# Transposes by DMA instead of TensorE in the first group of a two-layer hybrid decoder step

### Which function is being tuned?

```python
D_MODEL = 1024; BATCH = 16; SEQ = 2048; DEPTH = 2; DEC_BATCH = 128; DEC_SEQ = 8
HEAD_DIM = 64; N_HEADS = 8; KV_HEADS = 2; WINDOW = 128; D_FF = 2816
...
def token_mixer(x, ...):
    h = x @ w_in
    q, k, v, gu, gv, sb, sc, sh = jnp.split(h, offs, axis=-1)
    attn = swa_attend(qb, kk, vv, key_valid, sinks)    # 512 wide, blocks of 128 queries
    gv = layer_norm(gv, gmlp_ln_g, gmlp_ln_b)
    gm = gu * (tril(ws) @ gv + gmlp_bs)                # by chunks of 128 rows
    scv = sb * causal_dwconv(sc * sh, mixconv_w)
    gates = jax.nn.sigmoid(x @ w_gate + b_gate).reshape(B, T, N_BRANCH, D_MODEL)
    merged = (gates[:, :, 0] * (attn @ p_attn) + gates[:, :, 1] * (gm @ p_gmlp)
              + gates[:, :, 2] * (scv @ p_conv))
    return merged @ w_o
...
for l in range(DEPTH):
    x = layer_norm(ALPHA * x + token_mixer(x, ...), ln1_g[l], ln1_b[l])
    up = causal_dwconv(x @ w_up, conv_w) + conv_b
    a, g = jnp.split(up, [D_FF], axis=-1)
    x = layer_norm(ALPHA * x + (jax.nn.silu(g) * a) @ w_down, ln2_g[l], ln2_b[l])
```

### What was edited?

In group 0 the attention outputs of the eight prompt tiles (both layers), the first four x tiles behind each output projection and the first six behind layer 0's second down projection are transposed by DMAs from SyncE's queue, as in the later groups. The attention outputs go to `ar` in place of `tb` before they are transposed. TensorE's transposes of them, ScalarE's copies and the wait of VectorE for the transpose two tiles before go away. The sample's attention output is not transposed in either kernel.

```diff
@@ -227,12 +227,11 @@
 
     def at(self, g, t):
 
-        return self.tb[:, 8 + t % 2, :] if g == 0 else self.ar[:, 20 + t // 2, (t % 2) * 512:(t % 2) * 512 + 512]
+        return self.ar[:, 20 + t // 2, (t % 2) * 512:(t % 2) * 512 + 512]
 
     def at_here(self, g, l, t):
 
-        s = ("atr", g, l, t)
-        return self.sg("act_at").at(s) if g == 0 else self.dm("atd%d" % t).at(s)
+        return self.dm("atd%d" % t).at(("atr", g, l, t))
 
     def new(self, e, waits):
 
@@ -337,7 +336,7 @@
 
     def by_dma(self, g, which, t):
 
-        return g > 0 and t < (4 if which == 1 else 6)
+        return t < (4 if which == 1 else 6)
 
     def xT_here(self, g, l, which, t0, n):
 
@@ -862,20 +861,6 @@
                                      lhsT=self.vc[q // 8][:, q % 8, lo:hi], rhs=P[:, gI, q * 32:(q + 1) * 32],
                                      start=False, stop=(q == 15))
                 r.then_inc(*sg("pe_pv").up(s))
-            elif k == "atr" and s[1] == 0:
-                _, g, l, t = s
-                b, before = self.take(s, 1, ("act_at", s))
-                for w in self.new("pe", [dm("ident").at("ident")]):
-                    e.wait_ge(*w)
-                for w in self.new("pe", before):
-                    e.wait_ge(*w)
-                for w in self.new("pe", [sg("dve_at").at(("pv", g, l, t))]):
-                    e.wait_ge(*w)
-                pb = ps[:, b, :].bitcast(BF16)
-                at = self.at(g, t)
-                for c in range(4):
-                    r = e.transpose(pb[:, c * 128:(c + 1) * 128], at[:, c * 128:(c + 1) * 128], self.identb[:])
-                r.then_inc(*sg("pe_atr").up(s))
             elif k == "wo":
                 _, g, l, t = s
                 b, before = self.take(s, 2, ("dve_res", s))
@@ -992,12 +977,6 @@
                     n = self.att_set(g, t) + ci * 2
                     e.activation(self.tb[:, n:n + 2, :].rearrange("p a b -> p (a b)"), self.pss(self.bank[u], 1024), AF.Exp,
                                  scale=0.125).then_inc(*sg("act_exp").up(u))
-            elif k == "atr" and s[1] == 0:
-                _, g, l, t = s
-                e.wait_ge(*sg("pe_atr").at(s))
-                pb = ps[:, self.bank[s], :].bitcast(BF16)
-                e.copy(self.ar[:, 0:4, t * 128:(t + 1) * 128], pb[:, 0:512].rearrange("p (c t) -> p c t", c=4)
-                       ).then_inc(*sg("act_at").up(s))
             elif k == "gv":
                 e.wait_ge(*sg("dve_gst").at(s))
                 st = self.gvst[:, s[3] % 4, :]
@@ -1222,8 +1201,6 @@
                 sc = self.att_s[:, t % 4, :]
                 pv = ps[:, b:b + 2, 0:260].rearrange("p g (h d) -> p g h d", h=4)
                 e.wait_ge(*sg("pe_pv").at(s))
-                if t >= 2 and g == 0:
-                    e.wait_ge(*sg("pe_atr").at(("atr", g, l, t - 2)))
                 e.tensor_tensor(sc[:, 0:8].rearrange("p (g h) -> p g h", g=2).unsqueeze(3), pv[:, :, :, 64:65],
                                 self.esink[:, l, :].rearrange("p (g h) -> p g h", g=2).unsqueeze(3), ALU.add
                                 ).then_inc(*sg("dve_den").up(s))
@@ -1596,7 +1573,7 @@
                 _, g, l, which, t = s
                 e.wait_ge(*sg("dve_ln").at(("lnm", g, l, 0, t) if which else ("lnm", g, l - 1, 1, t)))
                 e.dma_start_transpose(out=self.xT[:, :, t * 128:(t + 1) * 128], in_=self.y16(which, t)).then_inc(*dm("xd%d" % t).up(s))
-            elif k == "atr" and s[1] > 0:
+            elif k == "atr":
                 _, g, l, t = s
                 e.wait_ge(*sg("dve_at").at(("pv", g, l, t)))
                 e.dma_start_transpose(out=self.ar[:, 0:4, t * 128:(t + 1) * 128], in_=self.at(g, t)).then_inc(*dm("atd%d" % t).up(s))
```

### What did one profiled run look like?

How to read it: one execution, slowest core, us unless ns; L and a number is a source line. 1 busy time by engine, 2 the same in 40 slices (tenths; PEclk the granted TensorE clock), 3 DMA queues, 4 the chain that set the end, 5 groups by cost and what they waited for, 6 DMA issues and landing times.

```text
span 4111.4 us, 65522 instructions; the slowest of 8 cores (4100.7 to 4111.4 us)
## 1 busy us (share of the span) xinstructions
PE 3998.2 (97%) x21318; PEld 1910.6 (46%) x21728; DVE 2615.1 (64%) x3279; ACT 1729.0 (42%) x3118; POOL 1010.2 (25%) x1411
## 2 busy tenths in 40 slices
PE   6999999999999999999999999999999999999998
PEld 3454455554444444444444444444444444444444
DVE  3747576567666576656576475674856656775657
ACT  2227464236442254424443264532734235442444
POOL 0004432006310054201530033220521005420243
PEclk9999999999999999999999999999999999999999
DMA  9667655675673322233343232222325232222321
GB/s 175 155 148 146 150 126 121 128 150 137 158 198 100 110 93 80 69 107 111 98 109 122 80 115 98 67 80 101 106 76 154 89 121 75 86 69 89 110 95 57
DMA packets 178846, 458.10 MB, mean 111 GB/s; under 512 B 83344, under 2 KB 98960, under 8 KB 155408
## 3 DMA queue, kind: packets, MB, share of 16 engines
q0 software_dynamic: 63136, 296.01, 27.7%
q1 hardware_dynamic: 100112, 86.57, 8.4%
q10 hardware_dynamic: 15264, 71.31, 4.5%
HBM read 426.93 MB, written 95.62 MB: 127 GB/s over the span
## 4 chain that ended last, share of the span: by engine, by line
PE 86%; DVE 6%; issue 4%; DMA 3%; ACT 1%; DVEq 0%; POOL 0%; another core or an unknown queue 0%; ACTq 0%; POOLq 0%
PE ps L698 57%; PE ps L909 15%; PE ps L728 8%; PE ps L750 2%; PE ps L890 2%; DVE x_tok L1411 2%; DVE x_tok L1159 2%; DMA xT<-xpT 1%; DMA wr<-wpk 1%; DMA wr<-wscr 1%; PE ps L740 1%; PE ps L832 1%; PE ps L785 0%; PE ps L665 0%; PE ps L764 0%
## 5 line engine op out<-in xcount | busy, mean ns | idle before, releaser
L698 PE MATMUL ps<-xT,wr 128*128 128x512 bf16 (+1 forms) x12549 | 2592.4, 362 | 63.5 <-DMA wr<-wpk 19.9
L698 PEld LDWEIGHTS ps<-xT,wr 128*128 128x128 bf16 x12816 | 1194.0, 98 | 1391.0 <-issue 81.3
L1055 ACT ACTIVATE tw<-ps,prm 128x1024 f32<-128x1024 f32 (+1 forms) x460 | 462.0, 1006 | 510.8 <-PE ps L698 502.6
L1432 DVE SCALAR_TENSOR_TENSOR tw<-ps,prm,tw 128x1023 f32<-128x1023 f32 (+1 forms) x460 | 473.7, 1030 | 274.5 <-ACT upc L1075 119.9
L909 PE MATMUL ps<-ar 128*128 128x512 bf16 x2845 | 626.9, 379 | 3.1
L1025 ACT ACTIVATE tb<-ps,prm 128x1024 bf16<-128x1024 f32 (+1 forms) x200 | 216.2, 1081 | 701.3 <-PE ps L698 701.2
L1434 DVE SCALAR_TENSOR_TENSOR tw<-ps,prm,tw 128x1022 f32<-128x1022 f32 (+1 forms) x460 | 474.5, 1031 | 49.4 <-DVE tw L1432 1.8
L1496 POOL DMA_DIRECT2D wr<-wscr x198 | 110.9, 560 | 1471.8 <-PE ps L728 707.6
L1549 POOL TENSOR_TENSOR ar<-tw 128x1024 bf16<-128x1024 f32 (+1 forms) x230 | 425.7, 1851 | 179.8 <-ACT tw L1086 174.6
L909 PEld LDWEIGHTS ps<-ar 128*128 128x128 bf16 x2904 | 283.8, 98 | 341.7 <-issue 0.8
L1372 DVE TENSOR_TENSOR tw<-ps,tb 128x1024 f32<-128x1024 f32 (+1 forms) x136 | 158.1, 1162 | 372.9 <-PE ps L728 372.5
(11 more groups left out here) (136 smaller groups left out, 2838.1 us busy)
## 6 DMA issues: line engine op xcount, KB each, us to landing
wr<-wscr POOLq DMA_DIRECT2D x108, 1024.0 KB, 5.2
wr<-wscr POOLq DMA_DIRECT2D x72, 768.0 KB, 4.5
wr<-wpk POOLq DMA_DIRECT2D x36, 1024.0 KB, 11.5
wscr<-wr ACTq DMA_DIRECT2D x36, 1024.0 KB, 5.4
wr<-wpk POOLq DMA_DIRECT2D x24, 768.0 KB, 9.4
wscr<-wr ACTq DMA_DIRECT2D x24, 768.0 KB, 8.5
ar<-wdscr POOLq DMA_DIRECT2D x12, 1536.0 KB, 8.6
x_tok<-xp SPq DMA_DIRECT2D x32, 512.0 KB, 5.5
```

What stands on the lines that cost most here:

```text
L698: r = e.matmul(ps[:, b + h // 512, 0:m], lhsT=W[:, kc, c0:c0 + 128], rhs=self.xT[:, kc, t0 + h:t0 + h + m], start=(kc == 0), stop=(kc == 7))
L1055: e.activation(c, P, AF.Identity, bias=self.p_fcb(l, col), scale=self.p_fcw(l, 2, col)).then_inc(*sg("act_up").up(s))
L1432: e.scalar_tensor_tensor(c[:, 1:n], P[:, 0:n - 1], w1, c[:, 1:n], ALU.mult, ALU.add).then_inc(*sg("dve_tap1").up(s))
```

### How long did it take before?

| what | value |
|---|---|
| time, median of 3 | 4110.65 us (4109.4 to 4113.06) |
| the profiled execution | 4112.96 us, span of its slowest core 4111.4 us |
| spans of the 8 cores | 4100.7 to 4111.4 us, granted clock 0.995 to 0.996 |
| busy: TensorE, VectorE, ScalarE, GpSimd | 97%, 64%, 42%, 25% |
| TensorE transposes of x up to 1150 us (L665) | 216 of 128x128, 8 a tile |
| TensorE transposes of attention outputs (L877) | 64 of 128x128, 4 a tile |
| pace of a tile in the output projection at 325 us | 3.90 us |
| DMA transposes of later groups, issue to landing, min/median/max | attention 2.4/3.2/6.3 us, x 3.0/3.1/5.2 us |
| DMA share of 16 engines' time up to 1150 us | weights in 41.1%, write-back 14.3%, SyncE's queue 9.5% |
| 64 KB loads of state in group 0, issue to landing | 8.4 us |
| last two attention outputs of the second mixer | VectorE ends them at about 733 us; their first matmul in the merge starts at 745.17 us |

### What was expected?

TensorE, busy 97% of the span, was taken to set the time. Gains of 2.7 + 0.4 + 2 less 0.5 us of stall gave 4.6 us faster: 4106 us, range 4098 to 4113.

### What happened to the run time?

Change in run time: +1.4%.

The changed kernel took 1.0135 times as long as the one before, with a 95% interval of 1.0100 to 1.0169: 41 to 69 us more than 4110.65 us, where 4106 us was forecast. The profiled execution took 4178.38 us.

A forecast was written before the change was run, and what follows sets the result against it.

The forecast's parts named there:

- the price of a DMA transpose in the first group: In group 0, transposes landing in 3.2 us, at most 6.3, as in later groups, cause no stall, or about 0.5 us.
- The strongest way to slower: At the first merge, x loads behind the last attention transpose meet weight loads; TensorE stalls some 15 us: 4121 us; slower 0.12.
- The seam behind the down projection: There six tiles of eight transposes leave TensorE, 0.45 us each, while VectorE has idle time: 2.7 us gained.
- VectorE's pace behind the output projection: There VectorE's 4.03 us a tile, slower than TensorE's 3.90, leaves 0.4 us gain of 3.6 us of slots.
- Attention outputs: In the mixers 16 x 4 transposes leave TensorE, some 4 us, partly swallowed by its VectorE wait: 2 us gained, both layers.

### Why was the prediction wrong?

**The main cause.** The changed kernel is slower by 1.35% because TensorE stands still behind both output projections of the first group, 21.8 to 53.8 us in all on the eight cores (median 39 us, and the median span of the cores grew by 39 us), waiting for x tiles that DMAs transpose. With these two seams alone put back on TensorE the loss was gone (4103.3 us by the median core, where the kernel before took 4104.5). With the up loads held until the tiles had landed, the waits fell to 9.1 to 11.7 us and the time to 1.0026 times the kernel before. With the down load held until they had landed, TensorE waited for a tile on no core, but the kernel took 15.3 us more than the kernel before, and on four cores its waits for weights were 13.5 to 23.4 us longer than with the seams on TensorE. So of a median wait of 39 us about 10 are left with the down load alone, and the other 29 need both loads. The same was seen in the later groups, which transpose by DMA already: with their down load made as slow as the first group's the time did not change, and with their up loads slow as well TensorE waited for transposed x up to 27.1 us in all on a core. The slowest core lost more than the median one, by longer waits (53.8 us) and by some 15 us at a lower clock ahead of the first seam, whose cause is not known.

The Trainium skill, page "DMA: Bandwidth & Descriptors", section "Queues, rings and completion order", says that each DMA engine goes round the queues that have work for it and changes over at packets. The counts of 342 to 343, and 449 to 449 with the up loads held, agree.

**The step that failed: the price of a DMA transpose in the first group.** The prediction took landings of 3.2 us, at most 6.3, from the later groups and added that small loads took some 8 us in the first. It expected no stall, or about 0.5 us, and asked only whether the attention outputs came in time. At the seams behind the output projection the longest landing on each core was 20.8 to 48.8 us, and TensorE waited 21.8 to 53.8 us. The trace of the kernel before already held what was needed (DMAs with their time to landing, first those of the first group, then one of the later groups, and the issue ahead of the first seam):

```profile
ar<-wdk POOLq DMA_DIRECT2D x4, 2816.0 KB, 30.3
...
ar<-wdscr POOLq DMA_DIRECT2D x4, 1280.0 KB, 11.2
...
309.12 1.09 POOL L1506 DMA_DIRECT2D ar<-wdk  x1
```

A load of 2816 KB with 30.3 us to landing is issued as the output projection starts, and is in flight beside the four tiles. The later groups load the same weights in two parts of 7.3 to 13.8 us, so that only their first tile or two can meet them. A landing read in one stage was carried to another with other traffic.

**The strongest way to slower was the right kind in the wrong place.** It named transposes that land late among weight loads, and gave 4121 us, but put them at the end of the mixer and gave the blame to the loads of x. There TensorE waited for a transpose once, on one core, for 1.7 us. The bulk load that mattered stood in the trace's list of DMAs.

**The seam behind the down projection: right.** Six tiles at 0.45 us were to give 2.7 us. With that part alone the kernel was 3.5 us faster (4101.0 against 4104.5 us, median core). TensorE paces that seam, and it has slack for late tiles: on core 5 of that kernel a landing took up to 13.3 us beside the last loads of up weights and the write-back of down weights, but these were over by about 593 us, and TensorE first needed a tile at 605.98 us.

**VectorE's pace behind the output projection: right and of no use.** It was forecast that VectorE's 4.03 us a tile would stay and leave only 0.4 us to be won from TensorE's 3.6 us of slots. The pace stayed, at 4.02 us, so little could be won from the start. A place where an engine has slack is a poor place to unload it.

**Attention outputs: sign wrong.** 2 us were to be won and 2.3 us were lost (4103.3 us with them, 4101.0 us without, the rest equal; 1.5 us by the mean of the four cores). The trace of the kernel with them shows a wait in each mixer that the other does not have, 4.1 and 4.2 us, for VectorE's normalization of the sample's attention output, while some short waits are gone: on four cores TensorE's waits for VectorE and ScalarE in the two mixers sum to 18.0 to 19.9 us with them and 14.1 to 15.2 us without. That is about 4 us more and uses up the 4 us of slots that the transposes left. Where the rest of the loss arises is not shown. In the changed kernel the 16 transposes no longer take a PSUM bank each, and the banks are dealt to the one that has been out longest, so that all users behind them get other banks. A matmul that now draws the bank of the sample's output has to wait for it. That this is the reason for the wait is read from the code and the wait's releaser; no run kept the old order of banks with the DMA transposes.

**What stays open.** On core 7, from 357 to 377 us, 1325 packets of the transposes took 87% of the 16 engines' time, 0.21 us each, while the engines moved 21 to 66 GB/s. On core 0, from 338 to 343 us, such a packet took 0.027 us (1990 of them, 68%). One for one with the load does not explain this, nor does anything in core 7's own queues. Cores 1, 4 and 6 have a like stretch, and these four cores waited 25.8 to 37.9 us at the first seam where the other four waited 5.7 to 21.0. So a part of the stall, on the slowest cores above all, has a cause that is not known. With the up loads held until the tiles had landed, no seam waited more than 6.4 us on any core.

### What carries over to other kernels?

Before work moves to a DMA, list the loads in flight at that very moment with their times to landing, and take the price from a stage with the same traffic.

### What did the runs show of the hardware?

- Two queues on the same DMA engines got equal numbers of packets, not of bytes: 0.70 MB against 0.09 MB in 5 us for 342 and 343 packets.
- A DMA transpose can hold the queue that issues it. On core 7 one issue took 24.3 us in place of 1.2, so SyncE's later DMAs stood behind it too: the four transposes held the queue from 333.44 to 378.24 us, and its next DMA was issued at 378.33.
- After a stall the clock charges more. On core 0 the granted clock was 0.50 (1.2 GHz, the lower of its two levels) from 348 to 353 us, with TensorE idle, and 0.62 on average over the next matmuls: 16 of them took 5.58 us, against 3.62 us at full clock, 2 us on top of the wait of 15.3 us.

```profile
348.00:353.00 5.00, 0.00 (x0) 0.00 (x0) 0.29 (x1) 0.00 (x0) 0.00 (x0) 0.50 1.02 214
353.70:359.00 5.30, 5.27 (x16) 2.02 (x17) 0.42 (x1) 1.08 (x3) 0.00 (x0) 0.62 0.14 57
```

These are the stretches of core 0 in the changed kernel: bounds and length in us, busy us of TensorE, its weight loads, VectorE, ScalarE and GpSimd with counts, then the granted clock, the DMA share and GB/s.
